# The MoBA mixer's outputs: values stationary on half of TensorE's columns, exponents scaled before they are turned, products that come out turned

## The chip, the cores and the metric

One core of one Trainium2 chip runs the whole program. The metric is the device time of one execution, in microseconds (us), as the median of several runs. The profile below is of one further execution of the same program.

## The reference, cut to what matters

The program is a stack of sixteen layers: four rounds of feed-forward, mixer, feed-forward, and then two rounds of another mixer and feed-forward. The second round's mixer is the MoBA attention, and only this one is changed. At 256 tokens with blocks of 256 keys there is one block, so it is plain causal attention of 16 heads, 64 wide:

```python
MOBA_HEADS = D_MODEL // HEAD_DIM          # 16 heads of 64
def masked_probs(scores, mask):
    p = jax.nn.softmax(jnp.where(mask, scores, NEG_INF), axis=-1)
    return jnp.where(mask, p, 0.0)
...
s_own = jnp.einsum('bqhd,bhkd->bhqk', qc, kown, preferred_element_type=jnp.float32)
p = masked_probs(scores, ...).astype(v.dtype)
o = einsum('bhqk,bhkd->bqhd', p, v)       # per head, 64 columns
return o.reshape(B, S, H * Dh) @ w_out    # 1024 x 1024
```

All of it is in float32. The large products are made of three: each operand is split into a high and a low part (XH and XL, HI and LO), and high times high, high times low and low times high are added.

## The kernel before, in words

**Steps.** `steps` lists the sixteen layers; each step has its own tiles in a shared stage of SBUF (`st.t`) and its own starting counts of every semaphore (`st.c`, from the table `signals`). Every engine's program is written out by hand, in one function for each kind of step, and the five run beside each other and meet on semaphores. Nothing is scheduled by a planner: what stands in an engine's function is its order.

**Weights.** SyncE's queue brings each weight tile to one of four RAW buffers. ScalarE makes HI of it, VectorE makes LO (`split`), six of each at a time, and TensorE takes them in order (`taken`).

**The MoBA mixer.** Six blocks of 512 columns of the input projection come first (`first_block`, `later_block`). Queries and keys are rotated and turned through HBM by VectorE and GpSimd (`exchange`), and the values stay as they are in TM, tokens on the partitions. Then come eight pairs of heads, i = 0 to 7, in `softmax_attention`, for each of which

- TensorE makes the scores (`pair_scores`, L888, with the mask added by L896) two pairs ahead;
- VectorE takes the rows' maxima (`maxima`, L2129 and L2130);
- ScalarE makes the exponents SB with their sums (`exps`, L1610) and VectorE the sums' reciprocals RC (`reciprocals`, L2134);
- TensorE turns the exponents, unscaled, so that the keys lie on the partitions (`probs_turned`, L702: six transposes, both heads, to banks 4 and 5), and ScalarE copies them to PT (`probs`, L1618);
- TensorE makes the outputs (`outputs`, L919): the turned exponents stand in the array and the 64 columns of a head's values run through, in six products of 128x64, three for each head, so the outputs have tokens on the partitions;
- VectorE scales them by the reciprocals while it copies them to M (`in_place`, L2226).

A float32 product is two instructions in the trace, and a transpose is one.

The output projection wants its input with features on the partitions. So `outputs_flipped` turns M, in two halves of eight transposes: one half stands before the turned exponents of the last pair, the other in the middle of the projection's product. ScalarE takes each half to XH (L1452) and VectorE to XL (L1918). `rows_of_outputs` is that product, 8 chunks of 128 features by 2 halves of the tokens (`rows_by`, L822).

**The order around the change.** In iteration i TensorE's program has the scores of pair i + 2, the turn of pair i, and the outputs of pair i - 1. ScalarE's has the copy of turned pair i and the exponents of pair i + 2. VectorE's has the reciprocals of pair i, the maxima of pair i + 2 and the outputs of pair i - 1. GpSimd has nothing to do here after the exchange, until the boundary to the next step.

**A neighbour.** The third round's mixer, `nsa`, has 16 units of two heads that are handled in another way, and its rows serve below. There GpSimd scales three pieces of the exponents (L2632) and VectorE a fourth (L2267) before TensorE turns them, and `outputs_by_columns` (L929) keeps a head's values in half of the array's columns and lets the turned exponents run through:

```python
for kt in range(2):
    for j in range(2):
        o = e.matmul(ps[64 * j:64 * j + 64, b, kt * P:S], v(kt),
                     PT[:, u % 2, j, 0:S] if kt == 0 else PT[:, u % 2, j, S:S + P], ...)
```

Its turn of a unit stands one iteration later in TensorE's program than in the MoBA mixer.

## Time and profile before

| what | value |
|---|---|
| median of 3 runs | 2743.33 us (2742.83 to 2743.88) |
| the profiled execution's own time | 2743.32 us |
| its span in the profile | 2741.4 us, 34534 instructions |
| VectorE busy | 1930.0 us (70%) |
| ScalarE busy | 1541.6 us (56%) |
| GpSimd busy | 532.7 us (19%) |
| the chain that ended last | PE 95%, DVE 2%, ACT 2%, issue 1% |
| granted clock of TensorE | nine tenths or more of 2.4 GHz in all 40 slices of the page |

The span runs from the first to the last instruction, and the execution's own time has 1.9 us around it. Busy time is the union of an engine's instructions; a matmul's recorded length is longer than the distance to the next one, so on TensorE it is the distance between starts that tells what something costs. The MoBA mixer's pairs of heads lie at 745 to 769 us of the span and the product after them at 769 to 793.

### The profile page before, as it was taken

To read this page: it belongs to the slowest core of one execution; us is meant where nothing else is said; L and a number is where in the kernel's file an instruction comes from. 1 tells how busy PE (TensorE), PEld (TensorE's weight loads), DVE (VectorE), ACT (ScalarE), POOL (GpSimd) and SP (SyncE) were. 2 spreads that over 40 slices of the span, in tenths; PEclk is the share of its full clock that TensorE was granted. 3 is DMA by queue.
4 is the path that set the end of the run, shared out by engine and by line. 5 is a ranking of instruction groups with operands and counts; after the bars stand their busy time and mean duration, and the time that the engine had idled before them with its cause. 6 is when DMAs were issued, how large, how long until landed. Compare 5 with 4: busy or idle time off the path is not lost.

```text
span 2741.4 us, 34534 instructions
## 1 busy us (share of the span) xinstructions
PE 2710.5 (99%) x12786; PEld 2211.8 (81%) x12786; DVE 1930.0 (70%) x2830; ACT 1541.6 (56%) x2646; POOL 532.7 (19%) x930
## 2 busy tenths in 40 slices
PE   8999999999999999999999999999999999999998
PEld 7887788888888888876888888788788788788787
DVE  6867777787667778667786776778764765745765
ACT  6547764654766465456654655765445444444543
POOL 3211221221112122115221211122110021110120
PEclk9999999999999999999999999999999999999999
DMA  9867488786748868761786896478675686754773
GB/s 293 291 224 255 159 273 276 225 282 229 254 144 276 287 213 280 244 209 50 226 292 225 270 306 221 153 253 290 231 241 192 196 262 225 249 193 164 237 244 114
DMA packets 386920, 633.89 MB, mean 231 GB/s; under 512 B 25760, under 2 KB 255136, under 8 KB 386496
## 3 DMA queue, kind: packets, MB, share of 16 engines
q1 hardware_dynamic: 350752, 535.02, 58.8%
q0 software_dynamic: 35856, 96.30, 11.0%
q8 instruction: 102, 1.67, 0.2%
q14 instruction: 66, 0.54, 0.1%
q10 hardware_dynamic: 144, 0.36, 0.0%
HBM read 593.26 MB, written 38.32 MB: 230 GB/s over the span
## 4 chain that ended last, share of the span: by engine, by line
PE 95%; DVE 2%; ACT 2%; issue 1%; DMA 0%; POOL 0%; SPq 0%; DVEq 0%; ACTq 0%
PE ps L732 40%; PE ps L822 28%; PE ps L738 20%; PE ps L702 2%; PE ps L888 1%; PE ps L919 1%; ACT SB L1610 1%; PE ps L791 1%; ACT JUNK L1446 0%; PE ps L929 0%; DVE M L2022 0%; PE ps L896 0%; DMA RAW<-in_ffn_w_in 0%; PE ps L864 0%; PE ps L1061 0%
## 5 line engine op out<-in xcount | busy, mean ns | idle before, releaser
L732 PE MATMUL ps<-HI,XH 128*128 128x512 f32 x2480 | 971.5, 392 | 3.3 <-DVE LO L1882 2.4
L732 PE MATMUL ps<-LO,XH 128*128 128x512 f32 x2480 | 965.7, 389 | 0.0
L1877 DVE TENSOR_TENSOR LO<-RAW,HI 128x1024 fp32r<-128x1024 f32 x468 | 566.5, 1219 | 335.4 <-ACT HI L1426 332.1
L1426 ACT ACTIVATE HI<-RAW 128x1024 fp32r<-128x1024 f32 x468 | 492.7, 1059 | 490.4 <-PE ps L822 291.5
L738 PE MATMUL ps<-HI,XL 128*128 128x512 f32 x2480 | 766.4, 390 | 0.5
L1882 DVE SCALAR_TENSOR_TENSOR LO<-RAW,GC,HI 128x512 fp32r<-128x512 f32 (+1 forms) x896 | 617.4, 742 | 143.0 <-ACT HI L1433 141.5
L1433 ACT ACTIVATE HI<-RAW,GC 128x512 fp32r<-128x512 f32 (+1 forms) x896 | 586.5, 714 | 198.1 <-PE ps L738 171.9
L732 PEld LDWEIGHTS ps<-HI,XH 128*128 128x128 f32 x2480 | 465.6, 188 | 105.0 <-DVE LO L1882 5.1
L738 PEld LDWEIGHTS ps<-HI,XL 128*128 128x128 f32 x2480 | 463.6, 188 | 105.4 <-DVE XL L1918 9.8
L732 PEld LDWEIGHTS ps<-LO,XH 128*128 128x128 f32 x2480 | 465.7, 188 | 94.9
L2570 POOL DMA_DIRECT2D AX<-turned x440 | 239.6, 551 | 364.5 <-DMA turned<-AT 307.4
L822 PE MATMUL ps<-HI,AH 128*128 128x512 f32 x856 | 265.1, 391 | 0.0
L822 PE MATMUL ps<-LO,AH 128*128 128x512 f32 x856 | 263.6, 389 | 0.0
L822 PE MATMUL ps<-HI,AL 128*128 128x512 f32 x856 | 263.6, 389 | 0.0
L822 PEld LDWEIGHTS ps<-HI,AH 128*128 128x128 f32 x856 | 159.5, 188 | 39.1 <-issue 6.9
L822 PEld LDWEIGHTS ps<-LO,AH 128*128 128x128 f32 x856 | 160.7, 188 | 33.5
L822 PEld LDWEIGHTS ps<-HI,AL 128*128 128x128 f32 x856 | 160.7, 188 | 33.5
L2565 POOL DMA_DIRECT2D turned<-AT x110 | 61.9, 563 | 520.8 <-DVE AT L2083 520.8
L1562 ACT ACTIVATE SG<-ps,ST 128x256 f32<-128x256 f32 x176 | 73.7, 470 | 130.5 <-PE ps L738 130.5
L2516 POOL TENSOR_TENSOR ST<-ST,NH 128x1 f32<-128x1 f32 x56 | 34.5, 617 | 554.2 <-DVE ST L1949 273.7
L2074 DVE SCALAR_TENSOR_TENSOR AF<-ps,ST,SG 128x256 f32<-128x256 f32 x176 | 77.0, 480 | 80.8 <-ACT SG L1562 80.8
L1912 DVE SCALAR_TENSOR_TENSOR ACC<-RAW,CS,ACC 128x512 f32<-128x512 f32 x168 | 126.2, 751 | 5.1
(226 smaller groups left out, 2198.8 us busy)
## 6 DMA issues: line engine op xcount, KB each, us to landing
RAW<-in_ffn_w_in SPq DMA_DIRECT2D x350, 512.0 KB, 5.0
RAW<-in_ffn_w_out SPq DMA_DIRECT2D x88, 1024.0 KB, 6.1
RAW<-in_w_ada SPq DMA_DIRECT2D x48, 1024.0 KB, 6.1
RAW<-in_w_in SPq DMA_DIRECT2D x44, 1024.0 KB, 5.2
RAW<-in_w_ffn_in SPq DMA_DIRECT2D x88, 512.0 KB, 5.0
turned<-AT POOLq DMA_DIRECT2D x110, 256.0 KB, 2.7
AX<-turned POOLq DMA_DIRECT2D x440, 64.0 KB, 3.8
RAW<-in_diff_w_in SPq DMA_DIRECT2D x24, 1024.0 KB, 5.2
```

The source lines that it names most:

```text
L732: e.matmul(ps[:, b + t, 0:nw], XH[:, k, t * P:(t + 1) * P], q[s][:, c * nw:(c + 1) * nw], start=(k == 0 and q is HI), stop=False)
L738: i = e.matmul(ps[:, b + t, 0:nw], XL[:, k, t * P:(t + 1) * P], HI[s][:, c * nw:(c + 1) * nw], start=False, stop=(k == 7))
L822: i = e.matmul(ps[:, 4 + 2 * t + nh, :], x(k, t), q[s][:, nh * 512:nh * 512 + 512], start=(k == 0 and q is HI and x is th), stop=(k == chu ...
L1426: e.activation(HI[n % NSPLIT][:, 0:t.width], RAW[t.buf][:, h * t.width:(h + 1) * t.width], ACT.Copy).then_inc(s_hi, 1)
L1433: i = e.activation(HI[n % NSPLIT][:, c * w:(c + 1) * w], RAW[t.buf][:, h * t.width + c * w:h * t.width + (c + 1) * w], ACT.Copy, scale=g[c])
L1562: o = e.activation(SG[:, i, t], ps[:, b + t, 0:S], ACT.Silu, scale=r)
L1877: e.tensor_tensor(LO[n % NSPLIT][:, 0:w], RAW[t.buf][:, at[1] * w:(at[1] + 1) * w], HI[n % NSPLIT][:, 0:w].bitcast(F32), ALU.subtract).the ...
L1882: i = e.scalar_tensor_tensor(out=LO[n % NSPLIT][:, c * w2:(c + 1) * w2], in0=RAW[t.buf][:, at[1] * w + c * w2:at[1] * w + (c + 1) * w2], s ...
L1912: e.scalar_tensor_tensor(out=A, in0=src, scalar=CS[:, kc:kc + 1], in1=A, op0=ALU.mult, op1=ALU.add).then_inc(s_ada, 1)
L2074: o = e.scalar_tensor_tensor(out=AF[:, i, t], in0=ps[:, b + t, S:2 * S], scalar=root_of(st, t)[0], in1=SG[:, i, t], op0=ALU.mult, op1=ALU. ...
L2565: e.dma_start(rows, AT[:, g % 2, :]).then_inc(s_bw[g % 2], 16)
L2570: e.dma_start(AX[32 * c:32 * c + 32, g % 3, :].rearrange("p (q n) -> p q n", q=4), rows[:, c * P:(c + 1) * P].rearrange("(q j) n -> j q n" ...
```

## The change

`softmax_attention` is parted in two: `diff_attention` is what it was for the other kind of step, and `moba_attention` is new. In it

- VectorE scales the exponents of the first 128 rows of both heads in place (`first_rows_weighted`), and GpSimd those of the other rows (two `tensor_scalar` of 128x256, one for each head), before TensorE turns them; the turn waits for both (`s_d0`, `s_df`);
- a pair's outputs are made with the values in the array, 64 columns for each head, head j on half j of the columns: two products over 256 tokens and two over 128 (`mixed`), and they come out with features on the partitions;
- ScalarE takes them from PSUM to XH (`pair_high`) and VectorE to XL (`pair_low`), pair by pair. M, the two flips and their copies go;
- the last pair is turned to banks 2 and 3, and its outputs stand behind the first chunk of the output projection, which waits for the low parts of four pairs at its first chunk and of eight at its second half of the tokens.

```diff
@@ TensorE @@
-            def probs_turned(st, i, nj):
+            def probs_turned(st, i, nj, b=4):
...
-                    o = turn(ps[:, 4 + j, :], [SB[:, i % 3, j, c * P:(c + 1) * P] for c in range(3)])
+                    o = turn(ps[:, b + j, :], [SB[:, i % 3, j, c * P:(c + 1) * P] for c in range(3)])
...
+            def moba_attention(st):
+                c, TM, PT = st.c, st.t["TM"], st.t["PT"]
+                def mixed(i):
+                    e.wait_ge(s_pt, c["pt"] + i + 1)
+                    if i >= 2:
+                        e.wait_ge(s_ol, c["ol"] + i - 1)
+                    for kt in range(2):
+                        for j in range(2):
+                            h = 2 * i + j
+                            o = e.matmul(ps[64 * j:64 * j + 64, 6 + i % 2, kt * P:S], TM[:, kt, 2048 + h * 64:2048 + h * 64 + 64],
+                                         PT[:, i % 2, j, 0:S] if kt == 0 else PT[:, i % 2, j, S:S + P],
+                                         start=(kt == 0), stop=(kt == 1), skip_group_check=True)
+                    o.then_inc(s_mix, 1)
+                for i in range(8):
+                    if i + 2 < 8:
...
+                        pair_scores(st, i + 2)
...
+                    e.wait_ge(s_d0, c["d0"] + i + 1)
+                    e.wait_ge(s_df, c["df"] + i + 1)
+                    probs_turned(st, i, 2, 2 if i == 7 else 4)
+                    if i >= 1:
+                        mixed(i - 1)
+                def ready(k, t):
+                    if (k, t) == (0, 0):
+                        e.wait_ge(s_pt, c["pt"] + 7)
+                        e.wait_ge(s_ol, c["ol"] + 4)
+                    elif (k, t) == (0, 1):
+                        e.wait_ge(s_ol, c["ol"] + 8)
+                def hook(k, t):
+                    if (k, t) == (0, 0):
+                        mixed(7)
+                    last_hook(st, k, t, 8)
@@ ScalarE @@
+                def pair_high(p):
+                    e.wait_ge(s_mix, c["mix"] + p + 1)
+                    e.activation(XH[:, p, :], ps[:, 6 + p % 2, 0:S], ACT.Copy).then_inc(s_oh, 1)
...
-                    if diff and i >= 1:
-                        sums(i - 1)
+                    if i >= 1:
+                        (sums if diff else pair_high)(i - 1)
...
+                else:
+                    split(st.w0 + 30)
+                    pair_high(7)
+                    split(st.w1 + 2)
@@ VectorE @@
-                def in_place(i):
+                def first_rows_weighted(i):
+                    v = SB[:, i % 3, :, 0:P]
                     e.wait_ge(s_rc, c["rc"] + i + 1)
-                    e.wait_ge(s_mix, c["mix"] + i + 1)
-                    e.tensor_tensor(M[:, :, i * P:(i + 1) * P].rearrange("p t (h d) -> p t h d", d=64),
...
+                    e.tensor_tensor(v, v, RC[:, i, 0, :].unsqueeze(2).to_broadcast([P, 2, P]), ALU.mult).then_inc(s_d0, 1)
+                def pair_low(p):
+                    e.wait_ge(s_oh, c["oh"] + p + 1)
+                    e.tensor_tensor(XL[:, p, :], ps[:, 6 + p % 2, 0:S], XH[:, p, :].bitcast(F32), ALU.subtract).then_inc(s_ol, 1)
...
                 for i in range(8):
                     reciprocals(st, i)
-                    if i == 7:
-                        outputs_low(st, 0)
+                    first_rows_weighted(i)
                     if i + 2 < 8:
                         maxima(st, i + 2, bank_of(i + 2))
-                    if i >= 1:
-                        in_place(i - 1)
-                in_place(7)
-                outputs_out(st)
+                    if i >= 2:
+                        pair_low(i - 2)
+                pair_low(6)
+                split(st.w0 + 30)
+                pair_low(7)
+                split(st.w1 + 2)
@@ GpSimd @@
                 exchange(st, 4)
+                for i in range(8):
+                    e.wait_ge(s_rc, st.c["rc"] + i + 1)
+                    for j in range(2):
+                        v = SB[:, i % 3, j, P:384]
+                        o = e.tensor_scalar(v, v, RC[:, i, 1, j:j + 1], None, ALU.mult)
+                    o.then_inc(s_df, 1)
```

On TensorE, from the scores of the last pair to the output projection, the order was this (L888 and L896 scores and mask, L702 from SB the turned exponents, L919 outputs, L702 from M the flip, L822 the output projection; CST holds the identity):

```order
L896 MATMUL ps<-MB_132,IB_131 128x128 x4
L702 MATMUL ps<-CST,SB_126 128x128 x6
L919 MATMUL ps<-TM_123,PT_127 128x64 x6
L702 MATMUL ps<-CST,SB_126 128x128 x6
L919 MATMUL ps<-TM_123,PT_127 128x64 x6
L702 MATMUL ps<-CST,M 128x128 x8
L702 MATMUL ps<-CST,SB_126 128x128 x6
L919 MATMUL ps<-TM_123,PT_127 128x64 x12
L822 MATMUL ps<-HI_51,XH 128x512 x2
```

and is now this (L1011 the outputs):

```order
L896 MATMUL ps<-MB_132,IB_131 128x128 x4
L702 MATMUL ps<-CST,SB_126 128x128 x6
L1011 MATMUL ps<-PT_127,TM_123 64x256 x2
L1011 MATMUL ps<-PT_127,TM_123 64x128 x2
L702 MATMUL ps<-CST,SB_126 128x128 x6
L1011 MATMUL ps<-PT_127,TM_123 64x256 x2
L1011 MATMUL ps<-PT_127,TM_123 64x128 x2
L702 MATMUL ps<-CST,SB_126 128x128 x6
L1011 MATMUL ps<-PT_127,TM_123 64x256 x2
L1011 MATMUL ps<-PT_127,TM_123 64x128 x2
L822 MATMUL ps<-HI_51,XH 128x512 x2
```

The flip is gone, each pair's outputs are four products for six, and the last pair's stand behind the first chunk of the projection, out of this piece.

On VectorE two iterations in the middle of the pairs were in this order (L2134 reciprocals, L2129 and L2130 maxima, L2226 outputs to M):

```order
L2134 RECIPROCAL RC_130<-SM_129 128x4
L2129 TENSOR_REDUCE NM_128<-ps 128x2
L2130 TENSOR_REDUCE NM_128<-ps 128x2
L2226 TENSOR_TENSOR M<-ps,RC_130 128x2x128
L2134 RECIPROCAL RC_130<-SM_129 128x4
L2129 TENSOR_REDUCE NM_128<-ps 128x2
L2130 TENSOR_REDUCE NM_128<-ps 128x2
L2226 TENSOR_TENSOR M<-ps,RC_130 128x2x128
```

and are now in this (L2187 reciprocals, L2280 first rows scaled, L2182 and L2183 maxima, L2285 low parts):

```order
L2187 RECIPROCAL RC_130<-SM_129 128x4
L2280 TENSOR_TENSOR SB_126<-SB_126,RC_130 128x2x128
L2182 TENSOR_REDUCE NM_128<-ps 128x2
L2183 TENSOR_REDUCE NM_128<-ps 128x2
L2285 TENSOR_TENSOR XL<-ps,XH 128x256
L2187 RECIPROCAL RC_130<-SM_129 128x4
L2280 TENSOR_TENSOR SB_126<-SB_126,RC_130 128x2x128
L2182 TENSOR_REDUCE NM_128<-ps 128x2
L2183 TENSOR_REDUCE NM_128<-ps 128x2
L2285 TENSOR_TENSOR XL<-ps,XH 128x256
```

A pair's reciprocals stand, as before, behind the maxima of the pair after it and one more instruction that waits for another engine; what is new is that GpSimd and then TensorE wait for them.

On GpSimd sixteen instructions stand between the exchange and the next boundary:

```order
L2642 DMA turned_qk<-AT_133 128x1024
L2647 DMA AX_134<-turned_qk 32x4x256 x4
L2677 TENSOR_SCALAR SB_126<-SB_126,RC_130 128x256 x16
L2574 TENSOR_TENSOR ST<-ST,NH 128x1 x2
L2600 TENSOR_SCALAR ST<-ST 128x1
```

Before, L2574's work of the boundary (there L2516) followed the exchange directly.

## Rows read from the trace of the kernel before

**Rows 1.** The page: busy time of each engine over the span

```profile
PE 2710.5 (99%) x12786; PEld 2211.8 (81%) x12786; DVE 1930.0 (70%) x2830; ACT 1541.6 (56%) x2646; POOL 532.7 (19%) x930
```

**Rows 2.** TensorE's timeline, MoBA pairs: start, length (us), engine, line, operation

```profile
746.44 0.82 PE L702 MATMUL ps<-CST,SB 128*128 128x128 f32 x6
...
758.61 1.45 PE L919 MATMUL ps<-TM,PT 128*128 128x64 f32 x12
759.99 0.93 PE L888 MATMUL ps<-KT,QT 64*128 64x128 f32 x8
760.85 0.40 PE L896 MATMUL ps<-MB,IB 128*128 128x128 bf16 x4
761.09 0.82 PE L702 MATMUL ps<-CST,SB 128*128 128x128 f32 x6
761.75 1.45 PE L919 MATMUL ps<-TM,PT 128*128 128x64 f32 x12
...
764.98 1.04 PE L702 MATMUL ps<-CST,M 128*128 128x128 f32 x8
765.86 0.82 PE L702 MATMUL ps<-CST,SB 128*128 128x128 f32 x6
...
769.12 0.71 PE L822 MATMUL ps<-HI,XH 128*128 128x512 f32 x2
...
792.81 0.39 PE L732 MATMUL ps<-HI,XH 128*128 128x512 f32 x1
```

**Rows 3.** TensorE's timeline in the mixer nsa

```profile
1255.57 0.83 PE L702 MATMUL ps<-CST,SB 128*128 128x128 f32 x6
1256.33 0.87 PE L929 MATMUL ps<-PT,TM 128*64 128x256 f32 x8
1257.13 0.93 PE L888 MATMUL ps<-KSW,QT 64*128 64x128 f32 x8
...
1283.58 0.87 PE L702 MATMUL ps<-CST,SB 128*128 128x128 f32 x6
```

**Rows 4.** GpSimd's timeline in nsa, and line L2632 (ns: least, median, most)

```profile
1248.53 1.02 POOL L2632 TENSOR_SCALAR SB<-SB,CG 128x256 f32<-128x256 f32 x1 [0.18 <-DVE CG L2264]
...
1281.05 2.40 POOL L2632 TENSOR_SCALAR SB<-SB,CG 128x256 f32<-128x256 f32 x3
...
L2632 POOL TENSOR_SCALAR SB<-SB,CG x48: 597/918/1301, 1232.7 to 1282.5; 128x256 f32<-128x256 f32 x32, 128x128 f32<-128x128 f32 x16
```

**Rows 5.** VectorE's timeline, MoBA pairs

```profile
745.93 0.17 DVE L2134 RECIPROCAL RC<-SM 128x4 f32<-128x4 f32 x1
...
750.75 0.42 DVE L2226 TENSOR_TENSOR M<-ps,RC 128x256 f32<-128x256 f32 x1 [1.23 <-PE ps L919]
...
761.29 0.42 DVE L2129 TENSOR_REDUCE NM<-ps 128x2 f32<-128x256 f32 x1 [0.61 <-PE ps L896]
761.63 0.68 DVE L2130 TENSOR_REDUCE NM<-ps 128x2 f32<-128x512 f32 x1
```

**Rows 6.** VectorE's timeline in nsa

```profile
1248.28 0.17 DVE L2264 TENSOR_TENSOR CG<-RC,GS 128x4 f32<-128x4 f32 x1
1248.47 0.29 DVE L2267 TENSOR_SCALAR SB<-SB,CG 128x128 f32<-128x128 f32 x1
...
1266.35 0.17 DVE L2264 TENSOR_TENSOR CG<-RC,GS 128x4 f32<-128x4 f32 x1
```

**Rows 7.** ScalarE's timeline, MoBA pairs, and line L1766 (ns)

```profile
761.95 0.81 ACT L1618 ACTIVATE PT<-ps 128x768 f32<-128x768 f32 x1 [0.72 <-PE ps L702]
...
764.24 0.83 ACT L1618 ACTIVATE PT<-ps 128x768 f32<-128x768 f32 x1
...
L1766 ACT ACTIVATE XH<-ps x8: 376/378/416, 1254.0 to 1288.1; 128x256 fp32r<-128x256 f32 x8
```

**Rows 8.** GpSimd's timeline in nsa, later

```profile
1264.08 5.03 POOL L2632 TENSOR_SCALAR SB<-SB,CG 128x256 f32<-128x256 f32 x6 [0.25 <-DVE CG L2264]
```

**Rows 9.** Windows: PE, PEld, DVE, ACT, POOL busy, then PEclk, DMA share, GB/s

```profile
1276.00:1286.00 10.00, 8.63 (x76) 5.79 (x73) 6.71 (x17) 6.05 (x21) 7.44 (x9) 1.00 0.34 106
```

More of the change, by code:

```diff
@@ L581, in build @@
             "sc": pair, "ma": {"mix2": 4}, "nm": soft, "ex": soft, "rc": soft,
-            "cf": {"diff": 8}, "df": {"diff": 8, "nsa": 16}, "p1": {"nsa": 16}, "d0": {"nsa": 16}, "pf": soft, "pt": soft, "mix": pair,
+            "cf": {"diff": 8}, "df": {"diff": 8, "moba": 8, "nsa": 16}, "p1": {"nsa": 16}, "d0": {"moba": 8, "nsa": 16}, "pf": soft, "pt": soft, "mix": pair,
             "eq": {"diff": 16, "mix2": 16}, "ev": {"diff": 8, "mix2": 4}, "er": {"diff": 8, "mix2": 4},
-            "ef": {"diff": 8}, "o": {"diff": 16, "moba": 8, "mix2": 16}, "cg": {"nsa": 16}, "co": {"nsa": 8},
-            "of": {"diff": 4, "moba": 4, "mix2": 4}, "oh": {"diff": 4, "moba": 4, "nsa": 8, "mix2": 4},
-            "ol": {"diff": 4, "moba": 4, "nsa": 8, "mix2": 4},
[2 rows of a table added]
+            "ol": {"diff": 4, "moba": 8, "nsa": 8, "mix2": 4},
             "pb": {"mix2": 4}, "pl": {"mix2": 2}, "pg": {"mix2": 4}, "ph": {"mix2": 4}, "pll": {"mix2": 4},
@@ L956, in pair_scores, with diff_attention @@
                        lambda j, c0, n: KT[64 * j:64 * j + 64, i, c0:c0 + n], False, bank_of(i))
-            def softmax_attention(st):
+            def diff_attention(st):
                 c, TM = st.c, st.t["TM"]
-                diff = st.kind == "diff"
-                nj = 1 if diff else 2
                 def value(i):
-                    if diff:
-                        return lambda j, kt: TM[:, kt, 2048 + i * P:2048 + (i + 1) * P]
-                    return lambda j, kt: TM[:, kt, 2048 + (2 * i + j) * 64:2048 + (2 * i + j + 1) * 64]
+                    return lambda j, kt: TM[:, kt, 2048 + i * P:2048 + (i + 1) * P]
                 def mixed(i):
                     e.wait_ge(s_pt, c["pt"] + i + 1)
-                    if diff and i >= 3:
+                    if i >= 3:
                         e.wait_ge(s_o, c["o"] + 2 * (i - 2))
-                    elif not diff and i >= 2:
-                        e.wait_ge(s_o, c["o"] + i - 1)
-                    outputs(st, i, st.t["PT"], i % 2, diff_bank(i) if diff else 6 + i % 2, nj, P if diff else 64, value(i))
+                    outputs(st, i, st.t["PT"], i % 2, diff_bank(i), 1, P, value(i))
                 for i in range(8):
@@ L990, in softmax_attention @@
                         e.wait_ge(s_ex, c["ex"] + 8)
-                        outputs_flipped(st, 0, 8 if diff else 4)
-                    e.wait_ge(s_df if diff else s_ex, c["df" if diff else "ex"] + i + 1)
-                    probs_turned(st, i, nj)
+                        outputs_flipped(st, 0, 8)
+                    e.wait_ge(s_df, c["df"] + i + 1)
+                    probs_turned(st, i, 1)
                     if i >= 1:
@@ L1018, in diff_or_moba @@
                         later_block(st, n, 512, in_values if n == 5 else None)
-                softmax_attention(st)
+                (diff_attention if st.kind == "diff" else moba_attention)(st)
             def nsa(st):
@@ L1612, in exps, with probs @@
                 o.then_inc(s_ex, 1)
-            def probs(st, i, nj):
+            def probs(st, i, nj, b=4):
                 e.wait_ge(s_pf, st.c["pf"] + i + 1)
@@ L1657, in sums @@
                                st.t["RC"][:, i, t, 0:1], s_eq)
+                def pair_high(p):
+                    e.wait_ge(s_mix, c["mix"] + p + 1)
+                    e.activation(XH[:, p, :], ps[:, 6 + p % 2, 0:S], ACT.Copy).then_inc(s_oh, 1)
                 for i in range(8):
-                    if i == 7:
+                    if i == 7 and diff:
                         outputs_high(st, 0)
-                    probs(st, i, 1 if diff else 2)
+                    probs(st, i, 1 if diff else 2, 2 if i == 7 and not diff else 4)
                     if i + 2 < 8:
                         exps(st, i + 2, bank_of(i + 2))
-                    if diff and i >= 1:
-                        sums(i - 1)
+                    if i >= 1:
+                        (sums if diff else pair_high)(i - 1)
                 if diff:
                     sums(7)
-                outputs_out(st)
+                    outputs_out(st)
+                else:
+                    split(st.w0 + 30)
+                    pair_high(7)
+                    split(st.w1 + 2)
             def nsa(st):
@@ L2217, in moba @@
             def moba(st):
-                c, TM, RC = st.c, st.t["TM"], st.t["RC"]
+                c, TM, RC, SB = st.c, st.t["TM"], st.t["RC"], st.t["SB"]
                 second_rows(st)
```

17 lines of the change are left out of this document (11 added, 6 removed), and 2 rows, old and new, of the table signals.

## The prediction

> **What bounds the kernel now.** First the page: TensorE is busy for 2710.5 of 2741.4 us [rows 1], so what is taken off its queue comes off the time, unless a wait takes its place. The second view is TensorE's timeline in the pairs of heads. One pair is, start to start, the turn (L702) 0.66 us, the outputs (L919) 1.38, the scores 0.86 and the mask 0.24, together 3.14, with no gap [rows 2]: before the change no other engine sets the pace here. The third view, the other engines' timelines, is read for what lies between a pair's scores and its turn, since the change puts work of VectorE and GpSimd there. On TensorE the first turn is at 746.44, the output projection starts at 769.12, and the next layer at 792.81 [rows 2].
>
> **What TensorE loses and gains.** The new outputs are, instruction for instruction, what nsa does in L929: 8 instructions in 0.80 us, and the turn ahead of them takes 0.76 [rows 3]. So turn and outputs of a pair cost 1.56 after and 2.04 before: 8 x 0.48 = 3.8 us less. Each of the two flips is 8 transposes, 0.88 us [rows 2]: 1.8 us less. Together 5.6 us of TensorE's work go, 0.20% of the run. That would be the whole gain if nothing new were waited for.
>
> I take 0.80 us for the outputs as the row has it. The Trainium skill, "TensorEngine Tiling (Array Packing)", sections "Theoretical Speedup" and "When to Use Tiling", advises just this swap where a head has 64 columns and puts it at up to twice the speed; that would be 0.69 us for 1.38, and my result below would be some 0.4 us lower, since four outputs lie on the path. The same page ("Key Properties") says that a change of tiling mode drains TensorE, and with that the trace agrees: 0.76 for 0.66 in the turn.
>
> **What is new ahead of a turn.** Once a pair's reciprocals begin, these follow:
> - 0.25 us to GpSimd's start: in nsa L2264 starts at 1248.28 [rows 6] and GpSimd at 1248.53 [rows 4].
> - Two GpSimd operations of 128x256. Three of nsa's, of 256, 128 and 256 elements, take 2.40 in a row, of which 0.60 is the middle one, so 0.90 each undisturbed; started just behind VectorE's scaling of 128x128 (0.29 us, rows 6) the first takes 1.02 [rows 4]. Here VectorE's piece is 128x256, from the same tile, which I put at 0.43: 128x256 out of PSUM takes 0.42 [rows 5]. It is 0.14 longer, so the first operation is put at 1.16 and both at 2.06.
> - 0.13 us from GpSimd's end to TensorE: 1281.05 + 2.40 = 1283.45, and the turn starts at 1283.58 [rows 3, 4].
>
> Together 2.44 us from reciprocals to turn, where before the turn waited for none of it. The bounds of the two operations: 1.80 if nothing disturbs them, and 2.60 if each takes as long as the longest of nsa's 48, 1.30 [rows 4]. I take 2.06, since the row of the same operation behind the same kind of neighbour is the nearest.
>
> **The first turn.** Its reciprocals start at 745.93 [rows 5], because VectorE has two low parts of weights ahead of them. The turn comes at 745.93 + 2.44 = 748.37; it was at 746.44 [rows 2], so 1.9 us are lost at once. Turn 1 follows after turn 0 and the scores, 0.76 + 1.10: 750.23 (GpSimd is done with pair 1 just before, at 748.24 + 1.80 + 0.13 = 750.17).
>
> **The pace after that.** VectorE takes a pair's reciprocals in order, behind the maxima of the next pair and one low part. So turn i leads to turn i + 2 along this path: turn 0.76, outputs 0.80, scores 0.86, mask to maxima 0.44 (760.85 to 761.29), maxima 0.94 (the second starts 0.34 after the first and what follows it about 0.08 before its 0.68 are over) [rows 2, 5], a low part 0.35 (as L2226, 0.42, less the same overlap), and 2.44: 6.59 us for two pairs, 3.30 a pair. TensorE's own work would allow 2 x 2.66 = 5.32, and before it took 6.28. The pace is therefore set by VectorE and GpSimd, and slower than before by 0.15 us a pair, though TensorE works less. Turn 3 is at 756.82 and turn 5 at 763.41. For turn 7 there are no maxima, but ScalarE's order: turn to ScalarE's copy 0.86 (761.09 to 761.95), copy and exponents of pair 7 2.29 (761.95 to 764.24), the high part of pair 4, 0.38 [rows 2, 7] and 0.04 for the hand-over, the low part 0.35, 2.44: 6.36. Turn 7 is at 769.77.
>
> **The end of the pairs.** Turn 7 and the outputs of pair 6 take 1.56: the projection starts at 771.33, against 769.12 before: 2.2 us late. In it, one flip goes (0.88) and the outputs of pair 7 come, 0.80 and 0.09 for the change of mode as in the turn: nothing. These outputs are taken by ScalarE and VectorE (0.38 and 0.42, each behind the split of one weight at most) while TensorE does chunks 1 to 3 for the first half of the tokens, three of 16 parts of the 23.7 us from 769.12 to 792.81, over 4 us: hidden. If that cover were gone, the 0.8 us and two hand-overs would show. The copies to XH and XL of the first seven pairs are hidden in the pairs' own gaps except where counted. GpSimd's 16 operations stand ahead of the next boundary's only, and no DMA is queued behind them until then: nothing.
>
> The sum: +1.9 at the first turn, then from turn 0 to the projection 22.96 us, where before it was 22.68 (746.44 to 769.12): +0.3; the rest 0. That is **+2.2 us**. The profiled execution took 2743.3 us, as the median does, so the forecast is **2745.5 us**. The bounds: 2.06 enters four times (first turn and three links), so 1.80 gives +1.2 and 2.60 gives +4.4.
>
> One rule would put it a little higher. In nsa VectorE's L2264, with two inputs in SBUF, starts at 1266.35, in the middle of GpSimd's unbroken row of operations from 1264.08 to 1269.11, and is over after 0.17 us [rows 6, 8]. By the Trainium skill, "SBUF — State Buffer", the two engines share a pair of ports that whichever starts first holds for its whole instruction, and the other one stands. Pair 1's scaling on VectorE would then stand until GpSimd ends pair 0 at 748.24 and hold up GpSimd in turn, turn 1 would be some 0.4 us later, and the sum +2.6. The trace shows VectorE not waiting for GpSimd's operation to end, so I leave it out.
>
> A measurement of this kernel can tell about 0.2% from no change, 5.5 us.
>
> **Rivals.**
> - *TensorE stays the bound.* GpSimd's time is hidden, since a turn stands two iterations behind its exponents, and the pairs go at 2.66. For it: in nsa GpSimd's three pieces, 2.49 us, mostly keep up; against it: there the turn stands an iteration later. All 5.6 us are gained but for the first wait, 1.9: -3.7, **2739.6 us**. Halfway, with operations of 0.60 each, the first turn is at 747.51 and a link 5.73: -1.2. Chance 0.10.
> - *GpSimd is held up by VectorE at nearly every operation.* Then each costs 1.30 or more; at 1.30 the sum is +4.4, and from 1.44 each (the two 0.82 above my 2.06, four times) it is over +5.5: slower, **2749 us**. For it: the 1.30 of the longest one [rows 4]. Against it: the median 0.92, and in these pairs VectorE does no splitting of weights. Chance of +4.4 and more 0.10.
> - *TensorE's clock falls.* From the scores ahead of turn 0, 1.10 before 746.44, to the projection it has 18.3 us of work (7 x 1.56, 0.76, 6 x 1.10) in 26.0, so it stands idle for 7.7, up to 2 at a time. At 1.2 GHz that work takes 36.6 and the pairs are 10.6 us longer than forecast: **2756 us**. Against it: from 1276 to 1286 it was busy for 8.63 of 10 us and the granted clock stayed at 1.00, that is 2.4 GHz [rows 9]. The Trainium skill, "TensorE: Matmul & The Clock Gate", has an idle TensorE gated to half its clock. Decided by whether the granted clock of the pairs is below 1.00. Chance 0.03.
> - *The change doesn't do what it says*: the two halves of the columns don't work beside each other and the outputs cost what they did. This is a case of the sum, under 1 us more.
>
> **The numbers.** My forecast's case, +1.2 to +4.4, has 0.77. Faster by over 0.2% needs nearly all 5.6 us, and the first wait alone forbids that, so it gets 0.02; slower by over 0.2% gets 0.06 from the second and third rival; the rest, 0.92, is no change. The range leaves out the upper ends of rivals two and three and the lower part of the first: 2741.5 to 2748.3.
>
> **What would show it.** Right: TensorE's work on turns and outputs 1.56 a pair, the first turn at about 748.4, gaps ahead of nearly every turn that end with GpSimd, turns 3.3 us apart on average, the projection at 771.3, and the time from there to the next layer as before (23.7 us). Wrong: turns that follow without a gap, the projection before 769.1 (then the path through VectorE isn't the one that binds), GpSimd's operations far from 1.16 and 0.90, or a difference that arises outside 745 to 793 us.

## The result, and the profile after

The changed kernel takes **2747.41 us** (median of 21 runs, 2747.16 to 2749.36); the kernel before took 2743.33 in the same comparison (21 runs, 2742.83 to 2744.12). The ratio is 1.0017, with a 95% interval of 1.0011 to 1.0023. That is slower by 4.1 us, inside the 5.5 us that were to count as no change and inside the range of the forecast, but 1.9 us over the forecast's own value.

The profiled execution of the changed kernel took 2749.36 us, the longest of its 21, with a span of 2747.2. It is therefore read for its pieces, and where its length matters the text says so. On the page, the busy time of each engine over the span:

```profile
PE 2712.7 (99%) x12738; PEld 2210.6 (80%) x12738; DVE 1931.0 (70%) x2834; ACT 1542.1 (56%) x2650; POOL 549.0 (20%) x946
```

GpSimd has 16 operations and 16.3 us more than in [rows 1], 1.02 us each. TensorE has 48 instructions fewer and yet 2.2 us more. The page cannot say how less work came to more busy time; the timeline can. Here is TensorE's in the MoBA pairs (columns as in [rows 2]: start, length, engine, line, operation; in brackets the idle time ahead and what ended it):

```profile
746.03 0.93 PE L888 MATMUL ps<-KT,QT 64*128 64x128 f32 x8
...
749.12 1.51 PE L702 MATMUL ps<-CST,SB 128*128 128x128 f32 x6 [1.83 <-POOL SB L2677]
750.57 1.66 PE L888 MATMUL ps<-KT,QT 64*128 64x128 f32 x8
...
753.28 0.87 PE L1011 MATMUL ps<-PT,TM 128*64 128x256 f32 x8
...
756.08 0.84 PE L702 MATMUL ps<-CST,SB 128*128 128x128 f32 x6 [0.74 <-issue]
...
759.07 0.84 PE L702 MATMUL ps<-CST,SB 128*128 128x128 f32 x6
...
762.64 0.84 PE L702 MATMUL ps<-CST,SB 128*128 128x128 f32 x6 [0.73 <-issue]
...
765.63 0.85 PE L702 MATMUL ps<-CST,SB 128*128 128x128 f32 x6 [0.15 <-issue]
...
769.20 1.21 PE L702 MATMUL ps<-CST,SB 128*128 128x128 f32 x6 [1.93 <-POOL SB L2677]
770.34 1.54 PE L1011 MATMUL ps<-PT,TM 128*64 128x256 f32 x8
771.99 1.31 PE L702 MATMUL ps<-CST,SB 128*128 128x128 f32 x6
...
774.03 0.74 PE L822 MATMUL ps<-HI,XH 128*128 128x512 f32 x2
...
797.87 0.39 PE L732 MATMUL ps<-HI,XH 128*128 128x512 f32 x1
```

Two things are to be seen. First, the new waits stand where they were expected: ahead of turn 0, then ahead of every other turn, up to turn 6, with GpSimd at the end of the two long ones. The shorter ones are marked "issue", but they end with GpSimd too: its two operations for pair 2 are over at 753.93 + 2.05 = 755.98 (the rows below), and turn 2 starts 0.10 later, at 756.08. From there on the turns come in couples, and from the first of a couple to the first of the next it is 6.56 (756.08 to 762.64, and to 769.20). Second, in two places the same instruction takes nearly twice as long: a turn 1.51 and 1.21 for 0.84, scores 1.66 for 0.93, outputs 1.54 for 0.87. The view by windows shows why (length, then busy time of PE, PEld, DVE, ACT, POOL with counts, PEclk, DMA share, GB/s):

```profile
744.00:749.00 5.00, 3.30 (x22) 2.16 (x20) 4.41 (x8) 3.47 (x5) 2.10 (x3) 1.00 0.42 112
749.00:752.50 3.50, 3.38 (x18) 2.43 (x19) 0.00 (x0) 1.83 (x7) 1.77 (x2) 0.51 0.40 140
752.50:769.50 17.00, 13.30 (x124) 8.95 (x123) 9.25 (x25) 14.05 (x54) 10.27 (x10) 1.00 0.00 1
769.50:773.00 3.50, 3.39 (x19) 2.31 (x17) 1.09 (x4) 1.19 (x2) 2.05 (x2) 0.51 0.00 0
773.00:776.00 3.00, 3.00 (x21) 1.90 (x21) 0.92 (x2) 2.14 (x3) 0.00 (x0) 1.00 0.00 0
```

Just behind each of the two long waits the granted clock is 0.51, the lower level of 1.2 GHz, and then 1.00 again. That is where the extra busy time comes from: slow instructions, not more of them. Between the two stretches, where TensorE is busy for 13.3 of 17 us, the clock stays whole.

GpSimd and VectorE beside the pairs (GpSimd's first row holds four operations, of pairs 0 and 1):

```profile
746.90 3.88 POOL L2677 TENSOR_SCALAR SB<-SB,RC 128x256 f32<-128x256 f32 x4 [14.37 <-DVE RC L2187]
753.93 2.05 POOL L2677 TENSOR_SCALAR SB<-SB,RC 128x256 f32<-128x256 f32 x2 [3.15 <-DVE RC L2187]
```

```profile
746.62 0.17 DVE L2187 RECIPROCAL RC<-SM 128x4 f32<-128x4 f32 x1
746.83 0.42 DVE L2280 TENSOR_TENSOR SB<-SB,RC 128x256 f32<-128x256 f32 x1
...
748.48 0.42 DVE L2280 TENSOR_TENSOR SB<-SB,RC 128x256 f32<-128x256 f32 x1
```

A pair's two operations take 2.05 us (forecast 2.06, from the operations of nsa in [rows 4]) and VectorE's first rows 0.42 (forecast 0.43). The first reciprocals are at 746.62, 0.69 later than in [rows 5], as are the scores at 746.03: this execution comes to the pairs late already (the section on the pairs says by what), so only distances inside it are compared. From those scores to the projection it is 28.00 us. Before, it was 1.10 + 22.68 = 23.78 [rows 2]; the forecast was 26.0.

### The profile page after: what moved, and what is told of

Its sections match the earlier page's. It is cut to its first block, busy times and chain, and to the rows that moved or that the text cites. A ratio compares the mean times of both kernels' runs of the same rounds, so it can differ in the third digit from the quotient of the medians.

```text
span 2747.2 us, 34451 instructions
## 1 busy us (share of the span) xinstructions
PE 2712.7 (99%) x12738; PEld 2210.6 (80%) x12738; DVE 1931.0 (70%) x2834; ACT 1542.1 (56%) x2650; POOL 549.0 (20%) x946
## 3 DMA queue, kind: packets, MB, share of 16 engines
q8 instruction: 101, 1.65, 0.2%
## 4 chain that ended last, share of the span: by engine, by line
PE 95%; DVE 3%; ACT 1%; issue 1%; POOL 0%; DMA 0%; SPq 0%; DVEq 0%; ACTq 0%
PE ps L732 40%; PE ps L822 28%; PE ps L738 20%; PE ps L702 2%; PE ps L888 1%; PE ps L791 1%; PE ps L919 1%; ACT SB L1654 0%; PE ps L929 0%; PE ps L896 0%; DMA RAW<-in_ffn_w_in 0%; PE ps L864 0%; DVE M L2075 0%; PE ps L1105 0%; DVE NM L2183 0%
## 5 line engine op out<-in xcount | busy, mean ns | idle before, releaser
L822 PE MATMUL ps<-HI,AH 128*128 128x512 f32 x856 | 265.3, 391 | 0.0
L822 PE MATMUL ps<-LO,AH 128*128 128x512 f32 x856 | 263.8, 389 | 0.0
L822 PE MATMUL ps<-HI,AL 128*128 128x512 f32 x856 | 263.8, 389 | 0.0
L822 PEld LDWEIGHTS ps<-HI,AH 128*128 128x128 f32 x856 | 159.6, 188 | 39.1 <-issue 6.9
L822 PEld LDWEIGHTS ps<-LO,AH 128*128 128x128 f32 x856 | 160.7, 188 | 33.5
L822 PEld LDWEIGHTS ps<-HI,AL 128*128 128x128 f32 x856 | 160.7, 188 | 33.4
L2574 POOL TENSOR_TENSOR ST<-ST,NH 128x1 f32<-128x1 f32 x56 | 34.6, 617 | 518.5 <-DVE ST L2054 263.1
```

The source lines that it names most:

```text
L822: i = e.matmul(ps[:, 4 + 2 * t + nh, :], x(k, t), q[s][:, nh * 512:nh * 512 + 512], start=(k == 0 and q is HI and x is th), stop=(k == chu ...
```

## The experiments

Two theories stood at the start. **Path**: most of what the change costs is the path reciprocals, GpSimd, turn, as forecast. **Clock**: what lies over the forecast is TensorE at 1.2 GHz behind the long waits, not a longer path. Each experiment was timed in five rounds against the kernel before (medians 2743.27 to 2743.38 in the three batches).

### e1_warm: no long stand, same waits

TensorE does 26 products that nobody reads while it waits for turns 0 and 6.

```diff
                         e.wait_ge(s_ex, c["ex"] + 2)
+                    if i in (0, 6):
+                        if i:
+                            e.wait_ge(s_pt, c["pt"] + i)
+                        for _ in range(26):
+                            e.matmul(ps[:, 4, 384:512], st.t["IB"][:, :], st.t["MB"][:, :], start=True, stop=True, skip_group_check=True)
                     e.wait_ge(s_d0, c["d0"] + i + 1)
```

> The changed kernel with 26 bf16 products of 128x128, used by nothing, on TensorE in the waits ahead of turn 0 and of turn 6 (about 1.5 us of work in waits of about 1.9). In the changed kernel's trace the granted clock is half in two stretches of the pairs, and each begins right with a turn that waited about 1.9 us for GpSimd. Theory (the idle time ahead of turns 0 and 6 brings the clock down, and that cost 2.0 us): both slow stretches go, the turns follow at the same times but at full clock, 2745.4 us. Rival (the clock falls whatever TensorE does there): no change, 2747.4. Second rival (the products themselves are in the way): above 2747.4.

Measured: 2746.25 us (2745.72 to 2746.95, 11 runs), ratio 1.0011 [1.0002, 1.0020]. TensorE's timeline:

```profile
746.39 1.61 PE L1030 MATMUL ps<-MB,IB 128*128 128x128 bf16 x26
748.38 0.84 PE L702 MATMUL ps<-CST,SB 128*128 128x128 f32 x6 [0.38 <-POOL SB L2682]
...
750.26 0.83 PE L702 MATMUL ps<-CST,SB 128*128 128x128 f32 x6
...
757.07 0.84 PE L702 MATMUL ps<-CST,SB 128*128 128x128 f32 x6
...
763.64 0.85 PE L702 MATMUL ps<-CST,SB 128*128 128x128 f32 x6
...
770.01 0.84 PE L702 MATMUL ps<-CST,SB 128*128 128x128 f32 x6 [1.08 <-POOL SB L2682]
...
771.59 0.73 PE L822 MATMUL ps<-HI,XH 128*128 128x512 f32 x2
```

```profile
749.00:752.50 3.50, 3.50 (x37) 2.37 (x34) 1.62 (x4) 3.23 (x11) 1.55 (x3) 1.00 0.14 50
```

More work on TensorE made the kernel 1.2 us faster. The clock is 1.00 over the whole execution, and with it whole the turns stand nearly where the forecast put them: 748.38 for 748.37, 750.26 for 750.23, 757.07 for 756.82, 763.64 for 763.41, 770.01 for 769.77, the projection 771.59 for 771.33. This run is the change without the fall of the clock, and it prices the fall at 1.2 us in the medians. In the profiled execution of the change it is more, 28.00 against 26.30 here: the first stretch costs 1.2 (turn 6 stands 23.17 us behind the first scores there and 21.99 here), the second 0.5.

### e4_moregp: one operation more on GpSimd

```diff
                     e.wait_ge(s_rc, st.c["rc"] + i + 1)
+                    m = M[:, i // 4, (i % 4) * 256:(i % 4 + 1) * 256]
+                    e.tensor_scalar(m, m, RC[:, i, 1, 0:1], None, ALU.mult)
```

> GpSimd scales one more piece of 128x256, of a tile that nobody reads, ahead of the two of each pair: 0.90 us more a pair. Theory (GpSimd's time is on the path once at the start, once more since pair 1 queues behind pair 0, and in three links): 0.9 x 4 + 0.8 = 4.4 us more, 2751.8, give or take 2 for the clock. Rival (GpSimd is mostly hidden and the clock alone made the difference): under 2 us more.

Measured: 2751.08 us (2750.75 to 2752.91, 6 runs), ratio 1.0030 [1.0018, 1.0041]. The first turn and turn 6:

```profile
749.13 1.02 PE L702 MATMUL ps<-CST,SB 128*128 128x128 f32 x6 [2.72 <-POOL SB L2679]
...
771.49 0.84 PE L702 MATMUL ps<-CST,SB 128*128 128x128 f32 x6 [2.38 <-POOL SB L2679]
```

In the pairs the turns are at 749.13, 756.57, 764.03 and 771.49, that is 7.45 us from couple to couple, 0.88 more than the 6.57 of e1_warm, and the first turn waits 2.72 us for GpSimd. The operation put in shows on the path whole and at its own length, as a path through GpSimd demands, four times in all. The median is 3.7 us over the change's, where 4.4 were expected: the 0.8 put down for pair 1, which queues behind pair 0, does not show, since TensorE is at the scores behind turn 0 for that long, at the lower clock (granted clock 0.58 from 749 to 753). The first of GpSimd's three operations takes 1.16 us here too, though it works on a tile that VectorE doesn't touch, and the two behind it 0.91 each: that both engines are at the same tile is not what makes the first one slower.

### e3_noscale: no scaling at all

Leaves out the scaling of the exponents by the reciprocals, on both engines; a turn waits for its exponents alone.

```diff
-                    e.wait_ge(s_d0, c["d0"] + i + 1)
-                    e.wait_ge(s_df, c["df"] + i + 1)
+                    e.wait_ge(s_ex, c["ex"] + i + 1)
...
-                    first_rows_weighted(i)
```

> Leaves out the scaling by the reciprocals, on VectorE and on GpSimd; the turn waits for the exponents alone. Everything on TensorE is as in the changed kernel. Theory (TensorE's own work fell by 5.6 us and only the scaling's wait takes it back): turns without gaps, pairs 2.66 us apart, clock at full, 2737.8 us. Rival (ScalarE's or VectorE's order sets a pace above 2.66 by itself): 2739 to 2742.

Measured: 2739.70 us (2739.22 to 2740.20, 11 runs), ratio 0.9986 [0.9977, 0.9995]. Something besides the scaling holds the end of the pairs, as TensorE's timeline shows:

```profile
759.83 0.82 PE L702 MATMUL ps<-CST,SB 128*128 128x128 f32 x6
...
761.83 0.85 PE L702 MATMUL ps<-CST,SB 128*128 128x128 f32 x6 [0.38 <-ACT PT L1661]
...
764.41 0.85 PE L702 MATMUL ps<-CST,SB 128*128 128x128 f32 x6 [0.93 <-ACT PT L1661]
```

Up to turn 5 the pairs go at TensorE's own 2.65 us. Turns 6 and 7 have no scores ahead of them to fill the time, and wait for ScalarE to copy the turned pair before. So 3.6 us is all that this arrangement could give even with the scaling at nothing, where the forecast counted 5.6 us of work saved.

### e2_early: reciprocals ahead of the low parts of weights

```diff
                 maxima(st, 1, bank_of(1))
-                projected(st, 5, TM, 0, 0)
-                for i in range(8):
+                for i in range(2):
                     reciprocals(st, i)
                     first_rows_weighted(i)
+                projected(st, 5, TM, 0, 0)
+                for i in range(8):
+                    if i >= 2:
+                        reciprocals(st, i)
+                        first_rows_weighted(i)
```

> VectorE makes the reciprocals of pairs 0 and 1 and scales their first rows ahead of the low parts of the last two weights, not behind them, so GpSimd can start some 4 us earlier. Theory: turn 0 waits no longer (about 1.8 us) and the slow stretch of the clock behind it goes (1.5 us), while the pace of the later pairs stays at 3.3 us and the wait ahead of turn 6 too: 2744.2 us. Rival (the path through maxima and GpSimd swallows the early start): only the start moves, less than 1 us, 2746.5 or more.

Measured: 2744.62 us (2744.08 to 2746.70, 11 runs), ratio 1.0006 [0.9997, 1.0015]; 2.8 us less than the change. In its timeline turn 0 follows the mask without a wait (746.26), turn 2 waits 1.09, turn 6 2.00, turn 7 1.08, and the projection is at 769.69; the clock is 1.00 throughout. Against e1, which has the wait but not the fall, it is 1.6 us less: that is the first wait (1.8 in the pairs of the two traces, 24.53 against 26.30). The other 1.2 of the 2.8 us is the clock, which doesn't fall where TensorE did not stand at the start.

### e6_dve: VectorE scales all rows

```diff
                     e.tensor_tensor(v, v, RC[:, i, 0, :].unsqueeze(2).to_broadcast([P, 2, P]), ALU.mult).then_inc(s_d0, 1)
+                    for j in range(2):
+                        v = SB[:, i % 3, j, P:384]
+                        o = e.tensor_scalar(v, v, RC[:, i, 1, j:j + 1], None, ALU.mult)
+                    o.then_inc(s_df, 1)
```

GpSimd's loop over the pairs goes.

> VectorE scales all rows (two operations of 128x256 more), GpSimd none, in the changed kernel's order. Theory (what costs is GpSimd's 2.06 us and its two hand-overs on the path, VectorE has room): from reciprocals to turn about 1.35 us for 2.44, each of the four places 1.1 us shorter, 2743 us and maybe another 1 to 2 less since the waits that bring the clock down are shorter. Rival (VectorE gets too full and delays the maxima): 2746 or more.

Measured: **2741.14 us** (2740.74 to 2741.74, 11 runs), ratio 0.9992 [0.9983, 1.0001]. VectorE and TensorE:

```profile
761.26 0.17 DVE L2187 RECIPROCAL RC<-SM 128x4 f32<-128x4 f32 x1
...
761.81 0.61 DVE L2283 TENSOR_SCALAR SB<-SB,RC 128x256 f32<-128x256 f32 x2
```

```profile
757.14 0.82 PE L702 MATMUL ps<-CST,SB 128*128 128x128 f32 x6
...
759.87 0.84 PE L702 MATMUL ps<-CST,SB 128*128 128x128 f32 x6
...
762.52 0.84 PE L702 MATMUL ps<-CST,SB 128*128 128x128 f32 x6 [1.00 <-DVE SB L2283]
...
765.08 0.85 PE L702 MATMUL ps<-CST,SB 128*128 128x128 f32 x6 [0.91 <-DVE SB L2283]
```

The two operations that take GpSimd 2.05 us take VectorE 0.61. From reciprocals to the end of the scaling it is 1.16, and the pairs go at 2.7 us. This one edit makes the kernel 6.3 us faster than the change, with the same work on TensorE, and puts it 2.1 us under the kernel before, though the interval of that last ratio just takes in 1. So it is not the turned outputs that cost the time but the engine that scales.

### e5, e7, e8: reciprocals ahead of the next maxima, three misses

In e5_order VectorE takes the reciprocals of pair i + 1 before the maxima of pair i + 2. e7_dve_early_order adds the edits of e2 and e6; e8_shared_early_order adds e2's and leaves one of the two operations on GpSimd.

```diff
+                reciprocals(st, 0)
+                first_rows_weighted(0)
                 for i in range(8):
-                    reciprocals(st, i)
-                    first_rows_weighted(i)
+                    if i + 1 < 8:
+                        reciprocals(st, i + 1)
+                        first_rows_weighted(i + 1)
                     if i + 2 < 8:
                         maxima(st, i + 2, bank_of(i + 2))
```

> On VectorE the reciprocals and the first rows' scaling of pair i + 1 stand ahead of the maxima of pair i + 2 (and of a low part), not behind them; nothing else is changed. Theory (the path turn, outputs, scores, maxima, low part, reciprocals, GpSimd sets the pace, 6.6 us for two pairs): a pair's reciprocals then wait for its exponents alone, turn i + 2 comes 3.3 + 2.44 = 5.75 us after turn i, the three links lose 2.3 us, 2745.1 us, the first wait unchanged. Rival (GpSimd's own 2.06 us a pair or ScalarE's order sets the pace): less than 0.5 us gained.

> VectorE scales all rows, pairs 0 and 1 ahead of the last two low parts of weights, and each later pair's ahead of the next maxima. Theory: the scaling leaves TensorE's path altogether, and the time is that without any scaling, 2739.7 us, to 2740.5. Rival (VectorE's 0.7 us more a pair delays maxima and exponents): 2742 or more.

> As e7_dve_early_order, but GpSimd keeps one of the two operations of 128x256 (head 1's) and VectorE takes the other. Theory (half of GpSimd's time fits beside TensorE once the order on VectorE is right): as without scaling, 2740 us. Rival (GpSimd's operation, held up by VectorE's two in a row, is 1.5 us or longer and still waited for): 2741 to 2743.

Measured: 2748.91 us (2747.29 to 2750.53), 2748.78 (2747.96 to 2749.27) and 2749.25 (2747.74 to 2750.48), 11 runs each: all three medians lie over the change's 2747.41, where 2745.1 and about 2740 were expected. e5's VectorE, then its ScalarE:

```profile
758.40 0.18 DVE L2187 RECIPROCAL RC<-SM 128x4 f32<-128x4 f32 x1 [1.52 <-ACT SB L1654]
...
758.96 0.42 DVE L2182 TENSOR_REDUCE NM<-ps 128x2 f32<-128x256 f32 x1
759.29 0.68 DVE L2183 TENSOR_REDUCE NM<-ps 128x2 f32<-128x512 f32 x1
...
761.82 0.18 DVE L2187 RECIPROCAL RC<-SM 128x4 f32<-128x4 f32 x1 [1.52 <-ACT SB L1654]
```

```profile
760.07 0.37 ACT L1654 ACTIVATE SB<-ps,NM 128x128 f32<-128x128 f32 x1 [0.72 <-DVE NM L2183]
```

A ring has closed. The reciprocals wait for the pair's exponents, the next maxima stand behind them on VectorE, and the next exponents wait for those maxima: 0.56 to the maxima, 1.1 for them with the hand-over, 1.75 for the exponents, 3.42 us a pair. A pair takes 0.14 more than the change's 3.28, and nothing is gained. In the change's own order VectorE takes those maxima while ScalarE is still at the exponents. (e5's profiled execution, at 2747.52, is one of its fastest, and its pairs are no longer than the change's, 27.82 us for 28.00. What its median has over the change's is not explained by this trace.)

In e7 the same ring is longer, as its VectorE and ScalarE show:

```profile
758.11 0.18 DVE L2187 RECIPROCAL RC<-SM 128x4 f32<-128x4 f32 x1 [1.51 <-ACT SB L1654]
...
758.67 0.61 DVE L2283 TENSOR_SCALAR SB<-SB,RC 128x256 f32<-128x256 f32 x2
...
759.53 0.68 DVE L2183 TENSOR_REDUCE NM<-ps 128x2 f32<-128x512 f32 x1
...
762.05 0.18 DVE L2187 RECIPROCAL RC<-SM 128x4 f32<-128x4 f32 x1 [1.51 <-ACT SB L1654]
```

```profile
760.30 0.37 ACT L1654 ACTIVATE SB<-ps,NM 128x128 f32<-128x128 f32 x1 [1.25 <-PE ps L702]
```

The two operations that VectorE took over stand in it too, between the reciprocals and the maxima: 1.08 to the maxima (758.11 to 759.19), 1.11 for them, 1.75 for the exponents, 3.94 us a pair. Here the profile puts the wait of the exponents down to a turn (L702) that ends at 760.23. By the program they do not wait for that one, pair 4's: these are pair 5's exponents, and their tile of SB was freed by the turn of pair 2, which started at 751.49. What they wait for are their own maxima, over at 759.53 + 0.68 = 760.21. In e8 the same wait is put down to the maxima, and it ends before pair 4's turn does (759.13 + 0.85 = 759.98):

```profile
759.75 0.37 ACT L1654 ACTIVATE SB<-ps,NM 128x128 f32<-128x128 f32 x1 [1.21 <-DVE NM L2183]
```

There the ring is 3.90 us. This is the rival that the expectation of e7 named. The scaling was made short, and the order put what was left of it on the ring. e7 and e8 also show the low clock, late in the pairs and behind a long stretch in which TensorE stood for a third of the time; e8's:

```profile
753.00:767.00 14.00, 9.01 (x79) 6.00 (x80) 8.62 (x23) 9.72 (x36) 4.62 (x4) 1.00 0.00 1
767.00:771.00 4.00, 2.27 (x14) 1.42 (x14) 2.17 (x7) 2.96 (x11) 1.15 (x1) 0.63 0.01 2
```

### e9, e10, e11: the order of the change, with the good edits together

e9_dve_early is e6 with e2. e10_dve_tail adds the following, for the two waits that e6 still has at the end. e11_shared_early is e2 with one operation on GpSimd and one on VectorE.

```diff
-                if i >= 1:
+                if i >= 1 and b == 4:
                     e.wait_ge(s_pt, st.c["pt"] + i)
...
+                    if i == 7:
+                        pair_low(4)
-                    if i >= 2:
+                    if i >= 2 and i != 6:
                         pair_low(i - 2)
```

> VectorE scales all rows as in e6_dve, in the order of the change, and the reciprocals and the scaling of pairs 0 and 1 stand ahead of the last two low parts of the block, as in e2_early. Theory (the pairs now go by ScalarE's exponents and copies, 2.65 us a pair, and only the first turn waits for VectorE): the 0.63 us that the first turn waited in e6_dve goes, the rest stays, 2740.6 us. Rival (the late low parts hold the last tokens of the block back, or the early start is given back at the copies of the turned pair, which stand behind the exponents): 2741.1 us as e6_dve, or up to 0.4 over it.

> As e9_dve_early; besides, the reciprocals and scaling of pair 7 stand ahead of the low part of pair 4, and the last turn, which writes banks of its own, no longer waits for the copy of pair 6. In e6_dve the last two turns waited 1.00 and 0.91 us. Theory (pair 7's reciprocals stood 0.7 us behind a low part that waited for ScalarE): the last turn comes about 0.7 us earlier and the projection with it, 2739.9 us. Rival (the outputs of pair 6 then wait for the low part of pair 4 or for the copy of pair 6 instead): 2740.6 us, as e9_dve_early.

> GpSimd keeps one of its two operations a pair (head 1), VectorE takes the other; order of the change, pairs 0 and 1 early as in e2_early. Theory (what held the pairs was that two operations of 1.03 us stand one behind the other on GpSimd between reciprocals and turn): with one left, the link of two pairs is 6.58 less 1.03, 5.55, 2.8 us a pair, close to ScalarE's 2.65, so 2741.2 us (0.6 over e9_dve_early). Rival (the operation is lengthened while VectorE works beside it, 1.2 us or more, and the clock falls in some executions): 2742.5 us or more.

| run | median us (11 runs) | ratio to before | first scores to projection, profiled |
|---|---|---|---|
| e9_dve_early | 2740.51 (2740.11 to 2742.14) | 0.9991 [0.9982, 0.9999] | 21.02 |
| e10_dve_tail | 2740.32 (2739.90 to 2741.84) | 0.9989 [0.9980, 0.9998] | 20.48 |
| e11_shared_early | 2742.17 (2741.83 to 2743.39) | 0.9996 [0.9988, 1.0005] | 21.83 |

e9 comes out as expected, 0.6 under e6. e10's turn 7 waits 0.35 us instead of 0.90 and its pairs are 0.54 shorter, but the medians are 0.2 apart, with ranges that overlap almost wholly: a gain seen in the trace and not in the time. Turn 6 still waits 1.00 us for VectorE:

```profile
762.15 0.85 PE L702 MATMUL ps<-CST,SB 128*128 128x128 f32 x6 [1.00 <-DVE SB L2283]
...
764.15 0.85 PE L702 MATMUL ps<-CST,SB 128*128 128x128 f32 x6 [0.35 <-DVE SB L2283]
...
765.73 0.72 PE L822 MATMUL ps<-HI,XH 128*128 128x512 f32 x2
```

e11 is 1.0 over its expectation. In its timeline every operation of GpSimd takes 1.16 us beside VectorE, for the 1.03 that were put in, and the last two turns wait for it, 1.10 and 1.07 us. VectorE's own 128x256 operation is recorded with 0.57 there, for 0.35 in e6. GpSimd's row for pair 6:

```profile
761.67 1.16 POOL L2682 TENSOR_SCALAR SB<-SB,RC 128x256 f32<-128x256 f32 x1 [1.59 <-DVE RC L2187]
```

Its pairs are 0.8 us longer than e9's; the other half of the 1.7 us between the medians isn't in the pairs and stays open.

e9 and e10 beat both kernels: about 3 us, 0.1%, under the kernel before, and 7 us under the change. The 2.8 us of e9's pairs are half of the 5.6 us of TensorE's work that the forecast counted as saved.

### The pairs account for the time

| profiled execution | scores to projection | against before | time | against before's 2743.33 |
|---|---|---|---|---|
| e3_noscale | 19.95 | -3.8 | 2740.20 | -3.1 |
| e10_dve_tail | 20.48 | -3.3 | 2739.96 | -3.4 |
| e9_dve_early | 21.02 | -2.8 | 2740.11 | -3.2 |
| e6_dve | 21.61 | -2.2 | 2740.85 | -2.5 |
| e11_shared_early | 21.83 | -2.0 | 2742.00 | -1.3 |
| e2_early | 24.53 | +0.8 | 2744.34 | +1.0 |
| e1_warm | 26.30 | +2.5 | 2746.30 | +3.0 |
| e5_order | 27.82 | +4.0 | 2747.52 | +4.2 |
| the change | 28.00 | +4.2 | 2749.36 | +6.0 |
| e7_dve_early_order | 28.84 | +5.1 | 2749.22 | +5.9 |
| e8_shared_early_order | 28.87 | +5.1 | 2749.32 | +6.0 |
| e4_moregp | 31.16 | +7.4 | 2750.96 | +7.6 |

All but the change's lie within 0.9 us of this; in e7 and e8 the low clock lasts into the projection, which is 0.8 and 0.5 longer than before. In the change's execution the granted clock also falls in three short places elsewhere in the program (about 282, 1766 and 1981 us from the start), which the edit doesn't touch. e3's has the first of them too (0.66 from 280 to 285, as in the change's), and these two come to the first scores at 746.0, all the others at 745.0 to 745.6: that one fall costs about 0.7 us. That the other two are the rest of the change's +6.0 is likely and wasn't tried. Why the clock falls there in some executions is open.

## Why the prediction was right, and what it missed

- **What bounds the kernel**: right. TensorE's queue has no gaps before the change, so its work counts, and the new waits count too. What the forecast called the path, reciprocals to GpSimd to turn, is the one that e4 lengthens and e6 shortens.
- **TensorE's own work**: right in the pairs. Turn and outputs take 0.77 and 0.80, as in [rows 3], and not the 0.69 that half the old outputs would be. A small term was missed in the projection: from 774.03 to 797.87 it is 23.84 us for the 23.69 of [rows 2], and 23.86 in e1. The outputs of pair 7 now stand between two chunks and change the mode twice, where the forecast had counted 0.09 once: +0.15 to +0.17 that it had at nothing. "5.6 us go" is right for the work, but not reachable: e3 got 3.6.
- **Ahead of a turn**: 2.44 forecast; here 746.62 to 749.12 is 2.50, with operations at 2.05 for 2.06. The rows of nsa, an operation of the same engine, shape and neighbours, gave it within 1%.
- **The first turn**, +1.9: right. e1 has it at 748.38.
- **The pace**, 6.59 us for two turns: measured 6.56, and 6.57 in e1. The whole forecast of the pairs, 26.0 us, stands in e1 at 26.3. So the mechanism was right, and at full clock its size within 0.3 us.
- **The sum's mis-sized term is TensorE's clock**, which the sum had at nothing. The third rival had it, but as all or nothing, "2756 us", with a chance of 0.03 and the sign "whether the granted clock of the pairs is below 1.00". It is below, but only in two short stretches, and that is worth 1.2 us in the medians, not 10.6. The evidence against it was a window of nsa with 8.63 of 10 us busy and the clock at 1.00 [rows 9]; all its idle time together, 1.37 us, is less than the single wait that the forecast itself put ahead of turn 0. The rule of the Trainium skill, "TensorE: Matmul & The Clock Gate", that an idle TensorE is gated to half its clock, is what the rows show (0.51 behind both long waits), and was priced over the wrong length.
- **The sum**: +2.2 forecast. In the medians +4.1 = 2.5 for the pairs at full clock, 0.2 for the projection, 1.2 for the clock, and 0.2 within the scatter. That this lies inside the range of +1.2 to +4.4 is in part luck: the upper end was set by slower operations on GpSimd, which did not come (2.05 for 2.06), and it was the clock that used it up.
- **The rivals**: "TensorE stays the bound" fell, since gaps stand ahead of turns 0, 2, 4 and 6; e6 and e9 come near it, up to their last two turns. "GpSimd is held up at nearly every operation" fell: a pair's two take 2.05. The halves of the columns do work beside each other, since the outputs take 0.80. The reading of [rows 6, 8] that VectorE's two-input operation does not wait for GpSimd's held too: pair 1's scaling on VectorE starts at 748.48, amid GpSimd's unbroken row from 746.90 to 750.78, and takes 0.42 as ever, and e1's turn 1 is at 750.26 without a wait. By the port rule of the Trainium skill, "SBUF — State Buffer", the turn would have come some 0.4 later by the prediction's estimate; the measurement decides against it here.

## What to carry to other kernels

When work moves off a full engine, price the hand-over by the path from the last input to the first user, and count how often in the loop that path is passed; the work saved is only the upper bound, and a run with the moved work left out shows how far it can be had. Where a step has to stand on a helper engine between two others, take the one that does it fastest, even if it is the busier one on the page: VectorE was busy for 70% of the span and GpSimd for 20%, and VectorE was the right place. Before putting a step forward in an in-order queue, look at what is then behind its wait. And where two instructions end within 0.02 us of each other, the profile's name for what ended a wait is a guess: ask the program which of the two is waited for.

## What the hardware showed unexpectedly

- The granted clock fell to 1.2 GHz in the middle of a program in which TensorE is busy for 99% of the span, just behind a single wait. Of the profiled executions, the three whose first turn waited 1.8 us or more with TensorE standing (the change 1.83, e5 1.83, e4 2.72) all had the low clock within 1.3 us of the end of it; e1, with products in that wait, and e2, e3, e6, e9, e10 and e11, in which the first turn waited 0.63 us or less, had it nowhere in the pairs. It is not the length of one wait alone: the clock stayed at 1.00 behind e2's turn 6, which waited 2.00 us, behind e4's, which waited 2.38 (TensorE was busy for 1.65 of the 4 us from 767 to 771), and behind e5's last two, which waited 1.77 and 2.06. What decides is open. Only one execution of each kernel was profiled, so how often it falls is open too; the change's runs lie in two groups, 2747.2 to 2747.6 (12 of 21) and 2748.1 to 2749.4, which a second fall in some of them, in the pairs or elsewhere, would explain, but that was not tried.
- Work that nobody needs, 26 small products in each of two waits, took 1.2 us off the time.
- VectorE multiplies 128x256 numbers by a column in 0.31 us (two in 0.61, e6), where GpSimd takes 0.90 undisturbed, 1.16 beside VectorE. The slowing is mutual but no standstill: one of VectorE's is recorded with 0.35 in e6, where GpSimd does nothing, and with 0.57 beside GpSimd in e11, while its two-input operation took 0.42 with and without GpSimd (once 0.50, in e5).
